# The down projection of an encoder layer as seven products of halves instead of eight

## The edit

Seven products of halves.

`hidT` of a quarter is split into halves of its 4096 hidden units and of its 512 positions, the weights into halves of hidden units and of output columns. Seven products of 32 matmuls each (A, B, D, E, F, G, H) stand in place of eight. GpSimd makes the five weight sums once, in the first attention stage, from `wdn` in f32, and stores 14 blocks of 1 MB in DRAM; the casts of `wdn` by DMA go. VectorE makes five sums of halves of `hidT` in each quarter. Products E, F and G, H accumulate on banks that hold A, B and D; ScalarE copies A, VectorE adds B to it (`e12`), GpSimd adds `e12` to the residual rows, and VectorE adds the rest. Two of a quarter's four output norms move into the next quarter's up projection. Other buffers move to make room (`wfc` goes to DRAM and back). All reordering of `mix`, `turn_h` and `x_out` around the products is in the diff.

```diff
-    wdn_s = nc.dram_tensor("wdn_s", [8, 128, 8 * 512], BF16).ap()
+    wdn_s = nc.dram_tensor("wdn_s", [14, 128, 8 * 512], BF16).ap()
+    wfc_s = nc.dram_tensor("wfc_s", [128, 8 * 516], BF16).ap()
...
+    DOWN = ((0, 0, False, "A"), (2, 1, False, "B"), (4, 2, False, "D"), (0, 6, True, "E"), (2, 5, True, "F"),
+            (4, 3, True, "G"), (0, 4, False, "H"))
...
+        def down(s, tq, p):
+            b0, _, goes_on, reader = DOWN[p]
+            left = (hidT[:, 0:16, 0:256], hidT[:, 16:32, 256:512], sumr if tq == 3 else sumh, hidT[:, 0:16, 0:256],
+                    sumw, hidT[:, 16:32, 0:256], hidT[:, 0:16, 256:512])[p]
+            until = a_e if reader == "A" else d_res
+            bks = [take(("down", s, tq, p, i), (until, (s, tq, reader, i)), b0 + i) for i in range(2)]
+            if p >= 2:
+                pe.wait_ge(d_sum.sem, d_sum.at((s, tq, p)))
+            def run(i, h):
+                n = 14 * tq + 2 * p + h
+                for c in range(8 * h, 8 * h + 8):
+                    if p < 2 and i == 0:
+                        pe.wait_ge(a_sq.sem, a_sq.at((s, tq, 16 * p + c)))
+                    ins = pe.matmul(bks[i][:, :], left[:, c, i * 128:(i + 1) * 128], wdn[s][n % 5][:, c % 8, :],
+                                    start=c == 0 and not goes_on, stop=c == 15, skip_group_check=True)
+                if h == 1:
+                    ins.then_inc(down_mm.sem, down_mm.tick((s, tq, p, i)))
+                elif i == 1:
+                    ins.then_inc(down_mm.sem, down_mm.tick((s, n, "chunk")))
+            for h in range(2):
+                n = 14 * tq + 2 * p + h
+                if p < 6 or h == 0:
+                    pe.wait_ge(wdn_in[n % 5].sem, wdn_in[n % 5].at((s, n)))
+                if p == 6 and h == 0:
+                    pe.wait_ge(wdn_in[(n + 1) % 5].sem, wdn_in[(n + 1) % 5].at((s, n + 1)))
+                for k in range(2):
+                    run(*((h, k) if p == 6 else (k, h)))
+                yield
         def mlp(s):
             for sub in range(4):
             pe.wait_ge(d_y.sem, d_y.at((s, 7, 3, "m")))
             for tq in range(4):
                 up(s, tq)
+                t0 = 4 * tq + 4
                 if tq < 3:
...
+                    mix(s, t0, 6)
+                for p in range(7):
+                    for h, _ in enumerate(down(s, tq, p)):
+                        if tq == 3 and s + 1 < NSEQ:
+                            if p < 6:
+                                x_tile(s + 1, 2 * p + h, 6 + h)
+                            else:
+                                x_tile(s + 1, 12 + 2 * h, 6)
+                                x_tile(s + 1, 13 + 2 * h, 7)
+                        elif tq < 3 and h == 0 and p == 3:
+                            mix(s, t0 + 3, 6)
+                        elif tq < 3 and h == 1 and p < 2:
+                            mix(s, t0 + 1 + p, 6)
+                        elif tq < 3 and h == 1 and p < 6:
+                            turn_h(s, t0 + p - 2, 6)
...
+        def first_out(s, tq, i):
+            act.wait_ge(a_sq.sem, a_sq.at((s, tq, 31)))
+            act.wait_ge(down_mm.sem, down_mm.at((s, tq, 0, i)))
+            copy(e12[:, i, :], bank[place["down", s, tq, 0, i]][:, :], a_e, (s, tq, "A", i))
...
+                    if tq > 0 and fc in (2, 6):
+                        o_out(s, 4 * tq - (2 if fc == 2 else 1))
...
+                for i in range(2):
+                    first_out(s, tq, i)
...
+        def left_sum(s, tq, p):
+            q = {(h, t): hidT[:, 16 * h:16 * h + 16, 256 * t:256 * t + 256] for h in range(2) for t in range(2)}
+            out, a, b, op = {2: (sumr if tq == 3 else sumh, q[0, 0], q[1, 1], ALU.add),
+                             4: (sumw, q[0, 1], q[1, 1], ALU.add),
+                             6: (q[0, 1], q[0, 1], q[0, 0], ALU.subtract),
+                             3: (q[0, 0], q[0, 0], q[1, 0], ALU.add),
+                             5: (q[1, 0], q[1, 0], q[1, 1], ALU.subtract)}[p]
...
+            dve.tensor_tensor(out=out, in0=a, in1=b, op=op).then_inc(d_sum.sem, d_sum.tick((s, tq, p)))
+        def quarter(s, tq, t, n, i):
+            return row[s][(4 * tq + 2 * t + i) % NROW][:, n * 512:(n + 1) * 512]
+        def second_out(s, tq, i):
+            dve.wait_ge(down_mm.sem, down_mm.at((s, tq, 1, i)))
+            dve.wait_ge(a_e.sem, a_e.at((s, tq, "A", i)))
+            dve.tensor_tensor(out=e12[:, i, :], in0=bank[place["down", s, tq, 1, i]][:, :], in1=e12[:, i, :],
+                              op=ALU.add).then_inc(d_res.sem, d_res.tick((s, tq, "B", i)))
+        def third_out(s, tq, i):
+            z = quarter(s, tq, 1, 1, i)
+            dve.wait_ge(down_mm.sem, down_mm.at((s, tq, 2, i)))
+            dve.wait_ge(p_e.sem, p_e.at((s, tq, i, 1)))
+            dve.tensor_tensor(out=z, in0=bank[place["down", s, tq, 2, i]][:, :], in1=z,
+                              op=ALU.add).then_inc(d_res.sem, d_res.tick((s, tq, "D", i)))
+        def off_diagonal_out(s, tq, p, i):
+            t = p - 3
+            zo, zd = quarter(s, tq, t, 1 - t, i), quarter(s, tq, t, t, i)
+            bk = bank[place["down", s, tq, p, i]]
+            dve.wait_ge(down_mm.sem, down_mm.at((s, tq, p, i)))
+            dve.wait_ge(d_res.sem, d_res.at((s, tq, "D", i)))
+            dve.tensor_tensor(out=zo, in0=bk[:, :], in1=zo, op=ALU.add).then_inc(
+                d_res.sem, d_res.tick((s, tq, "EF"[t] + "o", i)))
+            dve.tensor_tensor(out=zd, in0=zd, in1=bk[:, :], op=ALU.subtract).then_inc(
+                d_res.sem, d_res.tick((s, tq, "EF"[t], i)))
+        def diagonal_out(s, tq, p, i):
+            t = p - 5
+            z = quarter(s, tq, t, t, i)
+            dve.wait_ge(down_mm.sem, down_mm.at((s, tq, p, i)))
+            dve.wait_ge(d_res.sem, d_res.at((s, tq, "EF"[t], i)))
+            dve.tensor_tensor(out=z, in0=bank[place["down", s, tq, p, i]][:, :], in1=z,
+                              op=ALU.add).then_inc(d_res.sem, d_res.tick((s, tq, "GH"[t], i)))
...
+                t0 = 4 * tq + 4
+                nxt = s + 1 if tq == 3 and s + 1 < NSEQ else None
+                left_sum(s, tq, 2)
                 if tq < 3:
...
+                    mix(s, t0)
+                left_sum(s, tq, 4)
+                left_sum(s, tq, 6)
+                if tq < 3:
+                    mix(s, t0 + 1)
+                elif nxt is not None:
+                    x_out(nxt, 1)
+                left_sum(s, tq, 3)
+                left_sum(s, tq, 5)
+                for i in range(2):
+                    second_out(s, tq, i)
+                if tq < 3:
+                    mix(s, t0 + 2)
+                    h_out(s, t0)
+                elif nxt is not None:
+                    x_out(nxt, 3)
+                    x_out(nxt, 5)
+                for i in range(2):
+                    third_out(s, tq, i)
+                if tq < 3:
+                    mix(s, t0 + 3)
+                elif nxt is not None:
+                    x_out(nxt, 7)
+                for p in (3, 4):
+                    for i in range(2):
+                        off_diagonal_out(s, tq, p, i)
+                    if tq < 3:
+                        h_out(s, t0 + p - 2)
+                    elif nxt is not None:
+                        x_out(nxt, 2 * p + 3)
+                for i in range(2):
+                    diagonal_out(s, tq, 5, i)
+                if tq < 3:
+                    h_out(s, t0 + 3)
+                o_out(s, 4 * tq)
+                if nxt is not None:
+                    x_out(nxt, 13)
+                o_out(s, 4 * tq + 1)
+                if nxt is not None:
+                    x_out(nxt, 15)
+                for i in range(2):
+                    diagonal_out(s, tq, 6, i)
+                    if tq == 3:
+                        o_out(s, 4 * tq + 2 + i)
...
+        def combine_blocks(c):
+            b11, b12, b21, b22 = (blk[:, q, :] for q in range(4))
+            pool.wait_ge(blk_in.sem, blk_in.at(c))
+            pool.dma_start(out=wdn_v[c // 8, c % 8, :, 5:7, :], in_=blk[:, 0:4:3, :]).then_inc(
+                raw_out.sem, raw_out.tick(c, 16))
+            if c > 0:
+                pool.wait_ge(comb_out.sem, comb_out.at(c - 1))
+            for n, (out, a, b, op) in enumerate((
+                    (comb4[:, 0, :], b12, b22, ALU.subtract), (comb4[:, 1, :], b21, b11, ALU.subtract),
+                    (comb4[:, 2, :], b11, b22, ALU.add), (comb4[:, 3, :], b21, b22, ALU.add),
+                    (comb1, b11, b12, ALU.add))):
+                pool.tensor_tensor(out=out, in0=a, in1=b, op=op).then_inc(p_comb.sem, p_comb.tick((c, n)))
+            pool.wait_ge(p_comb.sem, p_comb.at((c, 4)))
+            pool.dma_start(out=wdn_v[c // 8, c % 8, :, 0:4, :], in_=comb4).then_inc(
+                comb_out.sem, comb_out.tick((c, 0), 16))
+            pool.dma_start(out=wdn_v[c // 8, c % 8, :, 4, :], in_=comb1).then_inc(
+                comb_out.sem, comb_out.tick(c, 16))
...
+        def spread(s, tq, i):
```

(137 more changed lines are left out.)

24 lines of the change are left out of this document (11 added, 13 removed).

## The computation

```python
D_MODEL, SEQ, BATCH, D_FF = 1024, 2048, 16, 4096
def _sq_relu_mlp(x, w_up, b_up, w_down, b_down):
    h = jnp.square(jax.nn.relu(jnp.einsum('bsd,df->bsf', x, w_up) + b_up))
    return jnp.einsum('bsf,fd->bsd', h, w_down) + b_down

def reference(...):
    h = x
    for layer in range(DEPTH):          # DEPTH = 1
        mix = _token_mixing(h, ...)     # attention and Fourier branches, gates, output projection
        h = _layer_norm(DEEPNORM_ALPHA * h + mix, ln1_g[layer], ln1_b[layer])
        ff = _sq_relu_mlp(h, w_up[layer], b_up[layer], w_down[layer], b_down[layer])
        h = _layer_norm(DEEPNORM_ALPHA * h + ff, ln2_g[layer], ln2_b[layer])
    return h
```

## The kernel as it stood

| | |
|---|---|
| time, median of 3 (lowest to highest) | 2185.23 us (2184.06 to 2185.73) |
| profiled execution, span of its slowest core | 2207.1 us |
| TensorE products busy | 2130.7 us (97%) |
| VectorE busy | 1050.9 us (48%) |
| ScalarE busy | 725.6 us (33%) |
| GpSimd busy | 338.1 us (15%) |
| mean granted TensorE clock, by core | 0.979 to 0.996 |
| chain that ended last, TensorE's share | 88% |
| `wdn` blocks: loads, size, median time from issue to landing | 64, 1024 KB, 8.1 us |

### Its profile

The page is one execution under the profiler, slowest core; times in us unless marked ns, Lnnn a source line. Parts: engine busy times, 40 slices in busy tenths (PEclk is TensorE's granted clock), DMA queues, the critical chain, the costliest instruction groups (busy, mean ns, idle before and its releaser), DMA issues.

```text
span 2207.1 us, 32962 instructions; the slowest of 8 cores (2167.9 to 2207.1 us)
## 1 busy us (share of the span) xinstructions
PE 2130.7 (97%) x11282; PEld 1034.4 (47%) x11282; DVE 1050.9 (48%) x1825; ACT 725.6 (33%) x1276; POOL 338.1 (15%) x299
## 2 busy tenths in 40 slices
PE   6999998999999999999999999989999999999997
PEld 3455555444444444444444555544444444444443
DVE  1225676543534445455242267764345454554533
ACT  2545654222321221322124455532223213122220
POOL 2000000000303214032120000000003140321402
PEclk9999999999988899999999999999999999999998
DMA  9774435777552362724841112155114527245342
GB/s 141 149 86 60 69 59 135 143 134 86 145 191 77 109 218 84 262 91 172 204 125 31 18 35 45 40 135 163 20 20 137 188 86 254 100 162 187 116 165 77
DMA packets 54564, 260.48 MB, mean 118 GB/s; under 512 B 8602, under 2 KB 8754, under 8 KB 34620
## 3 DMA queue, kind: packets, MB, share of 16 engines
q1 hardware_dynamic: 36052, 197.28, 25.9%
q0 software_dynamic: 18352, 61.09, 19.5%
HBM read 299.98 MB, written 38.28 MB: 153 GB/s over the span
## 4 chain that ended last, share of the span: by engine, by line
PE 88%; DMA 5%; DVE 3%; issue 2%; ACT 1%; POOL 1%; SPq 0%; DVEq 0%; POOLq 0%; ACTq 0%
PE bank L570 19%; PE bank L565 17%; PE bank L355 15%; PE bank L500 9%; PE bank L343 8%; PE bank L538 5%; PE bank L522 5%; DMA wup<-wup_s 3%; PE bank L439 3%; PE bank L415 2%; PE bank L469 1%; DMA rbc<-rden_s 1%; PE bank L551 1%; PE bank L390 1%; DMA xs<-x 1%
## 5 line engine op out<-in xcount | busy, mean ns | idle before, releaser
L565 PE MATMUL bank<-h1T,wup 128*128 128x512 bf16 x2048 | 463.2, 389 | 17.8 <-DMA wup<-wup_s 8.9
L570 PE MATMUL bank<-wdn,hidT 128*128 128x512 bf16 x2048 | 460.4, 386 | 0.9 <-ACT xT L646 0.9
L355 PE MATMUL bank<-xT,wqk 128*128 128x512 bf16 x1536 | 355.9, 380 | 0.5
L565 PEld LDWEIGHTS bank<-h1T,wup 128*128 128x128 bf16 x2048 | 202.9, 100 | 276.7 <-issue 76.2
L570 PEld LDWEIGHTS bank<-wdn,hidT 128*128 128x128 bf16 x2048 | 202.9, 99 | 244.6 <-issue 39.2
L1089 DVE TENSOR_SCALAR rr<-bank,pvec 128x512 f32<-128x512 f32 x256 | 191.0, 750 | 258.5 <-PE bank L565 257.5
L801 ACT ACTIVATE hidT<-rr 128x512 bf16<-128x512 f32 x256 | 161.1, 629 | 298.5 <-DVE rr L1089 298.2
L500 PE MATMUL bank<-xT,wg 128*128 128x512 bf16 x1024 | 231.2, 379 | 0.0
L355 PEld LDWEIGHTS bank<-xT,wqk 128*128 128x128 bf16 x1536 | 141.3, 98 | 174.1 <-issue 16.7
L890 DVE TENSOR_TENSOR acc<-bank,acc 65x512 f32<-65x512 f32 (+2 forms) x154 | 128.6, 870 | 129.8 <-PE bank L439 129.1
L729 ACT ACTIVATE PT<-bank 128x448 bf16<-128x448 f32 (+1 forms) x320 | 164.9, 568 | 38.4 <-PE bank L415 30.4
(11 more groups left out here) (96 smaller groups left out, 1752.8 us busy)
## 6 DMA issues: line engine op xcount, KB each, us to landing
wup<-wup_s SPq DMA_DIRECT2D x64, 1024.0 KB, 6.5
wdn<-wdn_s SPq DMA_DIRECT2D x64, 1024.0 KB, 8.1
row<-x SPq DMA_DIRECT2D x32, 512.0 KB, 8.4
out<-row SPq DMA_DIRECT2D x32, 512.0 KB, 2.7
wqk<-wqk POOLq DMA_DIRECT2D x24, 512.0 KB, 6.5
xs<-x POOLq DMA_DIRECT2D x32, 256.0 KB, 7.7
wup_s<-wup POOLq DMA_DIRECT2D x8, 1024.0 KB, 16.9
rbc<-rden_s SPq DMA_DIRECT2D x32, 256.0 KB, 4.8
```

What stands on the lines that cost most here:

```text
L355: ins = pe.matmul(bk[:, :], wqk[:, k % 2, which, dc, :], xT[s][:, dc, cs512(tq)], start=dc == 0, stop=dc == 7)
L565: ins = pe.matmul(bk[:, :], wup[:, n % 2, dc, j * 128:(j + 1) * 128], h1T[:, dc, :], start=dc == 0, stop=dc == 7)
L570: return pe.matmul(bk[:, :], hidT[:, fc, sub * 128:(sub + 1) * 128], wdn[s][(8 * tq + 4 * half + fc // 8) % 5][:, fc % 8, :], start=fc == ...
```

## Expected

TensorE, busy 97% of the span, was taken to bound the kernel where the change acts. 57.5 us off and 23 + 6 + 8 + 5 + 3 = 45 us on, net about 12 us off, gave 2173 us, range 2143 to 2203.

## Timing with the edit

Run time went up by 3.4%.

The changed kernel took 2263.67 us (median), against 2185.48 us for the kernel before on the same chip: ratio 1.0342, 95% interval 1.030 to 1.0384. It is slower by about 78 us; 2173 us had been forecast. One of the four executions of each kernel was a slow one (2314 and 2365 us), and the ratio leaves these two out.

The account below looks back on a forecast made before the run.

Parts of the forecast that it names:

- 101 us of GpSimd work off the path: First attention stage: 80 weight sums on GpSimd, about 1.27 us each, 101 us in all, off the path.
- 5 us for VectorE work that they disturb: First attention stage: VectorE work disturbed by GpSimd's weight sums may cost 5 us.
- a one-column VectorE operation that took 2.22 us: An operation read from the profile as held up by GpSimd's row operations; 6 us were put on such delays.
- 57.5 us of products: Down products, 460.4 us for 2048 matmuls: seven instead of eight take away an eighth, 57.5 us.
- the rest of the sum: Costs set against the saved products: 23 + 6 + 8 + 5 + 3 = 45 us.
- The waits of each next up projection for the last product's bank: End of a quarter: VectorE's 10.9 us against TensorE's 7.2 us; TensorE waits about 4 us, six times, 23 us.
- Down weights, 14 MB instead of 8 per quarter: Weights read per quarter grow from 8 to 14 MB; only 3 us, at the hand-over between the sequences.
- VectorE held up by GpSimd's row operations in the MLP: GpSimd's row operations hold VectorE up as well, put at 6 us.
- The two more norms behind the last product: At the very end of the kernel two more norms stand behind the last product: 8 us.
- The strongest way to slower that was named: VectorE's strictly ordered queue runs late mid-quarter; TensorE waits another 4 us in each of eight, giving about 2205 us.

## Afterwards

### Why the prediction was wrong

The main cause of the slowdown is the making of the weight sums in the first attention stage: the median delay of the first up projection was 67.8 us (654.9 against 587.1 us), and 83 us on the slowest core, which sets the time. With sums and block transfers both left out the delay was gone (587.4 us) and the kernel ran level with the one before, ratio 1.0003 (0.9955 to 1.0052). Two steps of the prediction failed here. It booked the sums as 101 us of GpSimd work off the path and gave 5 us for VectorE work that they disturb; the sums without transfers cost 45 us. And it put the transfers of the blocks in that stage at nothing; the transfers with the sums cut to almost nothing cost 22 us.

- **What the sums do.** A VectorE multiply of score tiles, both inputs in SBUF, stood until GpSimd's five sums of a block were all done: two multiplies took 6.94 us instead of 0.91 us. TensorE, in attention, ran out of multiplied tiles. With the sums and no transfers the delay was 45 us. When GpSimd also waited for each sum before the next, which lets VectorE in between, the same sums cost 9 us. So, where no transfers stand beside them, it is the unbroken hold that costs, far more than the 101 us of work. The prediction saw the mechanism in a one-column VectorE operation that took 2.22 us beside GpSimd's row operations; for the sums it gave it 5 us without a working, and did not ask how long one unbroken run of sums is. The Trainium skill, SBUF — State Buffer, "Who interferes with whom", says that a VectorE instruction with two SBUF inputs contends with a GpSimd one that reads SBUF, and the later is blocked until the other ends. The trace agrees in kind, but the block lasted for a run of five GpSimd instructions, 6 to 7 us, and for about one when gaps were put in (2.2 us at most). VectorE's additions that read one of their inputs from a PSUM bank kept their time (873 and 865 ns).
- **What the transfers do.** GpSimd loads the query and key weights from the same queue in which it waits for blocks to land and leave. With all transfers kept and 75 of the 80 sums cut from 512 to 8 columns the up projection was delayed by 22 us, with waits of 4 to 17 us for those weights. This step was missing from the prediction altogether.
- **Both limits stand side by side.** With GpSimd waiting for each sum before the next in the complete kernel only 2.5 us of the 67.8 came back, less than the cores differ: waits for VectorE fell from 40 to 14 us and waits for the query and key weights rose from 17 to 43 us. The wait moved to GpSimd's own chain of loading, summing and storing a block, in which the time of the sums counts however they are cut.
- **Less clock.** TensorE's granted clock between 160 and 450 us was 1.00 before and 0.88 after on core 6: part of that stretch ran at the lower of the two levels, 1.2 instead of 2.4 GHz. It was 0.98 to 1.00 on every core with sums and transfers left out, and 0.99 with all the sums made but in gaps and without transfers, where TensorE waited 11 us for VectorE; so most of this goes with the waits. Not all: with either the sums or the transfers left out, two cores had 0.87 with waits no longer than the others', and that is not explained.

The forecast gain in the MLP, 57.5 us of products less the rest of the sum, was the right mechanism and too large. The two MLPs and the end came to 2.6 us less in all (+1.3, -10.3, +6.4). What took the rest:

- The waits of each next up projection for the last product's bank, which VectorE reads only after two output norms, came as forecast: 4.4 us, six times, 26.4 us, where 23 us had been reckoned.
- Each of these waits cost more than its length, which the prediction left out. TensorE on core 5 of the changed kernel and on core 6 of the kernel before, 96 up products behind a wait (some records are missing):

```profile
772.30 22.57 PE L587 MATMUL bank<-h1T,wup 128*128 128x512 bf16 x96 [4.43 <-DVE row L1165]
```

```profile
730.64 20.88 PE L565 MATMUL bank<-h1T,wup 128*128 128x512 bf16 x94 [0.75 <-DMA wup<-wup_s]
```

  22.57 us against 20.88 us behind a wait of 0.75 us: 1.7 us more. This is one of the milder cases: the runs of 96 behind these waits took 22.3 to 23.8 us over all cores, 23.2 us on average, which is 2.3 us more each and 14 us over six. In the case shown the granted clock in the first 4 us behind the wait was 0.57 on average:

```profile
768.00:772.00 4.00, 0.00 (x0) 0.00 (x0) 2.38 (x6) 0.81 (x1) 2.68 (x3) 1.00 0.32 131
772.00:776.00 4.00, 3.70 (x10) 1.37 (x11) 0.97 (x3) 0.00 (x0) 3.86 (x3) 0.57 0.26 109
```

- Down weights, 14 MB instead of 8 per quarter, made TensorE wait 8 us (mean of the cores) where 3 us had been given, all at the hand-over between the sequences, as named.
- For VectorE held up by GpSimd's row operations in the MLP 6 us had been given. No wait of that size appeared: apart from that last bank TensorE waited for VectorE's up tiles for 3.3 us at most in all.
- The two more norms behind the last product cost 6.4 us, where 8 us had been given.

57.5 less 26.4, 14, 8 and 6.4 leaves about 3 us; measured were 2.6 us. So this account closes, though no run took the loss behind the waits apart from the waits. The strongest way to slower that was named, a VectorE queue late in the middle of each quarter, did not occur: no down product waited for VectorE. And the ordering of the tail is not simply repaired. In the kernel without sums and transfers, with the bank emptied before the norms, the six waits vanished, but the stores of the delayed rows stood ahead of the up weights in SyncE's queue, TensorE waited 47 to 60 us for those weights, and the kernel came to 1.0151 of the time before (1.0049 to 1.0253), where it had been level without that edit.

### What to carry to other kernels

Work on an idle engine is priced by whom it holds up and what stands behind it in its queue, not by its busy share: look for two-input SBUF operations of VectorE at the same time, ask how long one unbroken run of GpSimd is beside the slack of what waits, and see which loads the same queue issues. When two limits stand side by side, easing one may show nothing; take out both, and each alone. An order that frees a bank earlier can delay something else, and a queue that issues its transfers in order carries that delay to loads that have nothing to do with it.

### What the runs showed of the hardware that was not expected

- A VectorE multiply with two SBUF inputs is held by a whole back-to-back run of GpSimd operations: 6.3 us at the longest behind five sums of 1.25 us without transfers, 1.7 us once GpSimd waits for its own result between them. The gaps made a run of five 0.8 us longer (6.9 against 6.15 us), and without transfers the up projection came 36 us earlier.
- A wait of 4.4 us left TensorE at a granted clock of 0.50 to 0.57 in the next 4 us on cores 3, 5 and 6, and the runs of products behind such waits took 1.4 to 2.9 us longer, so that a wait of 4.4 us cost 5.8 to 7.3 us. Behind a wait of 0.75 us the clock stayed at 1.00, and the same products took 20.88 us.
- Two costs measured alone, 45 and 22 us, nearly added up to the 68 us of both, and yet letting GpSimd wait between the sums, which took 36 us off the first alone, gave back 2.5 us in the complete kernel. A sum that fits is no proof that the parts are independent.
